# A four-layer decoder step: gate chain moved beside the value units, pooling weights in four ring units, throwaway products in two waits

## The chip, the cores and the metric

The kernel runs on one core of one Trainium2 chip. The metric is the device time of one launch in microseconds (us). Before the change it is 1626.18 us, the median of three runs (1625.86 to 1628.54).

## What is computed

One inference step of a trunk of four layers over 256 prompt tokens and 8 x 8 sample tokens, so 320 columns (`NT`) in all; the model width is 1024, held as 8 tiles (`KT`) of 128 channels. Each layer has a token mixer and a gated feed-forward part (ConvFFN), each behind an RMSNorm, with residual adds. The reference, cut:

```python
for i in range(DEPTH):                 # 4 layers, kind = i % 4
    h = rmsnorm(x, norm_mix_g[i])
    # 0 chunk_mlp | 1 multiscale_pool | 2 conformer_conv | 3 gated_deltanet
    x = x + y
    x = x + conv_ffn(rmsnorm(x, norm_ffn_g[i]), ...)

def multiscale_pool(...):              # layer 1
    # trailing mean over 2/4/8/16 positions minus the token, four channel groups
    y = einsum('btgc,gcd->btgd', pooled, w_grp).reshape(...) * scale   # four 256x256 maps
def conformer_conv(...):               # layer 2
    z = a * sigmoid(gt); z = causal_dwconv(z)
    z = silu(layernorm(z + b_dw)); return z @ w_pw2 + b_pw2
def gated_deltanet(...):               # layer 3
    qkv = silu(causal_dwconv(h @ w_qkv)); q, k = l2norm(q), l2norm(k)
    beta = sigmoid(ab[..., :8])
    g = -exp(a_log) * softplus(ab[..., 8:] + dt_bias)   # the gate chain
    # cumulative sums of g in chunks of 64, their exponentials, then the chunked delta rule
    gate = silu(h @ w_g)
```

## The kernel before

The kernel is written engine by engine, with an order of its own on each and semaphores between them. Nothing is scheduled by a program: the order in the code is the order on the engine.

**The weight ring.** Weights come in "units": for one output tile, up to 8 blocks of 128x128. SyncE's queue loads unit `u` into `raw[u % 4]` (`load`); ScalarE rounds it to `whi` (`split_hi`, often called two units early through `ahead`); GpSimd subtracts to get `wlo` in two halves (`split_lo`, semaphores `half_ready` and `lo_ready`); TensorE makes three products for each block (`unit`: high by high, high by low of the activations, low by high, lines 770 to 772) into one PSUM bank; VectorE evicts it and raises `evac`. The activations have a high part (`Gh`, `Hh`, by ScalarE) and a low part (`Gl`, `Hl`, by VectorE). Units are counted through the whole kernel (`START`), and slot and semaphore values follow from the number.

**Layer 1, pooling** (the stretch from about 360 to 402 us of the span). When layer 0's last output tile is done, TensorE turns the normalised tokens (`turn_x`), sums the squares (`column_sums`, `norm_stat`), ScalarE takes roots, and VectorE scales twelve band matrices (lines 1921 to 1923) and takes the reciprocal `R` (line 1926). Then comes a loop over the 8 tiles: TensorE pools tile `m + 2` with band products in plain fp32 (`pool_tile`, lines 864 to 868, bank `mixb[m % 2]`), ScalarE and VectorE split it into `Hh` and `Hl` (lines 1464 and 1932), TensorE runs unit `m` (two blocks), VectorE adds it into `X` (line 1942) and makes `Gl` and the running sum of squares `ssq` (`residual`, lines 1730 and 1740), ScalarE makes `Gh` and `sq` (lines 1294 and 1296). `pool_states` on GpSimd writes a new state from `R` and `Gf`. `Gf` shares its memory with `Gh`, so ScalarE may write `Gh` only after it. The pooling weights are 8 units of two blocks (`b_grp`), one for each output tile. The up-projection (`f_up`) follows, whose first unit needs `Gh` and `Gl` of all 8 tiles.

**Layer 2, conformer.** Behind the convolution a LayerNorm stands alone on the path: sums of squares on TensorE (line 1004), root, reciprocal, then Silu and the split of each tile (lines 1506, 1282, 1723), and only then the units of `c_pw2`.

**Layer 3, gated DeltaNet.** Four small units (`d_ab`) give the gates' inputs `AB`, 16 units `d_qk` the queries and keys, 16 units `d_vg` values and output gates by turns (`vg_half` handles two units on ScalarE and VectorE). The gate chain (Sigmoid, Exp, Ln on ScalarE, lines 1558 to 1563; a turn on TensorE; a masked product for the cumulative sum; a turn back; more exponentials; columns) is threaded through these by three counters, `ab_v`, `ab_a` and `ab_t` (of VectorE, ScalarE and TensorE). `l2_sum` (line 1023) sums the squares of one head's queries or keys. Unit 4 of `d_qk` is rounded by ScalarE inside `qk_body(0)`, behind the Silu of unit 0.

## Time and profile before

| | |
|---|---|
| median of 3 runs | 1626.18 us |
| the profiled execution: time, span | 1627.81 us, 1626.1 us |
| TensorE busy | 1560.9 us (96% of the span) |
| GpSimd, VectorE, ScalarE busy | 1058.5, 811.0, 712.8 us |
| mean granted TensorE clock | 0.983 of full |
| the chain that ended last, by engine | TensorE 90%, VectorE 5%, ScalarE 2% |

The span is the time from the first to the last instruction. Times below are microseconds from its start. The granted clock of TensorE is 1.00 at 2.4 GHz and 0.50 at 1.2 GHz. TensorE is busy almost always, so what counts is where it waits and where its clock is at the lower level.

### The profile page before, as it was taken

The numbers are of one execution on the slowest core, as the hardware profiler recorded it, in microseconds if no ns is written. First come the engines' busy times: TensorE is split into PE (matmuls) and PEld (weight loads), VectorE is DVE, ScalarE is ACT, GpSimd is POOL, SyncE is SP. The second block draws the span as 40 slices with busy tenths as digits, with TensorE's granted clock in tenths as the row PEclk, the third lists the DMA queues.
The fourth block names the chain that finished last, engine by engine and source line by source line (L and its number), as shares of the span: only waits on it lengthen the run. The fifth ranks groups of instructions, "written<-read, shape, count | busy, mean of one in ns | idle before, by whom it ended". The sixth has DMA issues, their size and how long they took to land.

```text
span 1626.1 us, 32573 instructions
## 1 busy us (share of the span) xinstructions
PE 1560.9 (96%) x10386; PEld 1507.1 (93%) x10386; DVE 811.0 (50%) x1782; ACT 712.8 (44%) x1364; POOL 1058.5 (65%) x994
## 2 busy tenths in 40 slices
PE   5999999999999999998999999899999999999997
PEld 5999999998999998885999999899888888999997
DVE  3355555016555414877555531465667776555402
ACT  5555444444444434224644434546434333544432
POOL 5557887754777678541777767666655556777674
PEclk9999999997999999999999999999999999999999
DMA  5434444542444655220455545544412224444353
GB/s 191 128 113 161 146 146 158 143 114 95 151 153 155 153 149 165 68 78 26 138 165 165 157 120 148 166 130 130 138 37 85 87 89 152 142 154 153 116 153 107
DMA packets 87740, 212.47 MB, mean 131 GB/s; under 512 B 25488, under 2 KB 33200, under 8 KB 87536
## 3 DMA queue, kind: packets, MB, share of 16 engines
q1 hardware_dynamic: 87664, 211.49, 42.4%
q8 instruction: 43, 0.70, 0.2%
q14 instruction: 33, 0.27, 0.1%
HBM read 201.80 MB, written 9.66 MB: 130 GB/s over the span
## 4 chain that ended last, share of the span: by engine, by line
PE 90%; DVE 5%; ACT 2%; issue 1%; DMA 1%; POOL 1%; DVEq 0%; SPq 0%; POOLq 0%; ACTq 0%
PE bank L770 25%; PE bank L771 25%; PE bank L772 25%; PE bank L982 4%; PE bank L1115 1%; PE bank L1137 1%; PE bank L1126 1%; DVE ssq L1740 1%; PE bank L1175 1%; PE bank L1023 1%; ACT Gh L1294 0%; DMA raw<-in_a_in 0%; DMA fst<-in_d_st 0%; PE bank L1205 0%; DVE Gl L1730 0%
## 5 line engine op out<-in xcount | busy, mean ns | idle before, releaser
L574 POOL TENSOR_TENSOR wlo<-raw,whi 128x512 fp32r<-128x512 f32 (+3 forms) x404 | 463.4, 1147 | 422.9 <-ACT whi L1259 389.1
L770 PE MATMUL bank<-Gh,whi 128*128 128x320 f32 x1928 | 605.7, 314 | 23.8 <-DVE Gl L1730 18.6
L771 PE MATMUL bank<-Gl,whi 128*128 128x320 f32 x1928 | 598.0, 310 | 0.0
L772 PE MATMUL bank<-Gh,wlo 128*128 128x320 f32 x1928 | 598.0, 310 | 0.0
L576 POOL TENSOR_TENSOR wlo<-raw,whi 128x512 fp32r<-128x512 f32 (+2 forms) x404 | 480.6, 1190 | 0.0
L1259 ACT ACTIVATE whi<-raw 128x1024 fp32r<-128x1024 f32 (+3 forms) x404 | 375.6, 947 | 53.1 <-PE bank L772 42.8
L770 PEld LDWEIGHTS bank<-Gh,whi 128*128 128x128 f32 x1928 | 363.8, 189 | 28.2 <-issue 18.2
L771 PEld LDWEIGHTS bank<-Gl,whi 128*128 128x128 f32 x1928 | 364.2, 189 | 1.5
L772 PEld LDWEIGHTS bank<-Gh,wlo 128*128 128x128 f32 x1928 | 363.9, 189 | 0.0
L770 PE MATMUL bank<-Hh,whi 128*128 128x320 f32 x912 | 286.8, 314 | 8.3 <-DVE Hl L1723 6.3
L771 PE MATMUL bank<-Hl,whi 128*128 128x320 f32 x912 | 283.8, 311 | 0.0
L772 PE MATMUL bank<-Hh,wlo 128*128 128x320 f32 x912 | 283.8, 311 | 0.0
L770 PEld LDWEIGHTS bank<-Hh,whi 128*128 128x128 f32 x912 | 172.6, 189 | 11.9 <-issue 6.6
L1328 ACT ACTIVATE bank<-bank,par 128x336 f32<-128x336 f32 x88 | 45.3, 515 | 308.3 <-DVE bank L1769 308.3
L771 PEld LDWEIGHTS bank<-Hl,whi 128*128 128x128 f32 x912 | 173.1, 190 | 0.1
L772 PEld LDWEIGHTS bank<-Hh,wlo 128*128 128x128 f32 x912 | 173.0, 190 | 0.0
L1803 DVE TENSOR_TENSOR X<-bank,X 128x320 f32<-128x320 f32 (+1 forms) x32 | 15.7, 492 | 245.5 <-PE bank L772 245.5
L1759 DVE TENSOR_TENSOR fpad<-bank,R 128x256 f32<-128x256 f32 x88 | 37.4, 425 | 179.2 <-PE bank L772 179.1
L1294 ACT ACTIVATE Gh<-X,par 128x320 fp32r<-128x320 f32 (+1 forms) x56 | 31.5, 562 | 125.2 <-DVE X L1803 76.9
L1794 DVE TENSOR_TENSOR tmp<-bank,R 128x320 f32<-128x320 f32 x88 | 43.2, 491 | 55.1 <-PE bank L772 55.1
L1730 DVE SCALAR_TENSOR_TENSOR Gl<-X,par,Gh 128x320 fp32r<-128x320 f32 (+1 forms) x56 | 40.4, 722 | 47.3 <-ACT Gh L1294 47.3
L1764 DVE TENSOR_SCALAR bank<-fpad,par 128x336 f32<-128x336 f32 x88 | 50.3, 571 | 21.9 <-DVE fpad L1760 21.6
(336 smaller groups left out, 1810.5 us busy)
## 6 DMA issues: line engine op xcount, KB each, us to landing
raw<-in_f_up SPq DMA_DIRECT2D x176, 512.0 KB, 3.4
raw<-in_f_down SPq DMA_DIRECT2D x64, 384.0 KB, 3.2
raw<-in_f_down SPq DMA_DIRECT2D x64, 320.0 KB, 3.2
raw<-in_c_pw SPq DMA_DIRECT2D x24, 512.0 KB, 3.6
raw<-in_a_in SPq DMA_DIRECT2D x16, 512.0 KB, 3.6
raw<-in_d_qk SPq DMA_DIRECT2D x16, 512.0 KB, 4.1
raw<-in_d_vg SPq DMA_DIRECT2D x16, 512.0 KB, 3.6
raw<-in_a_out SPq DMA_DIRECT2D x8, 512.0 KB, 3.5
```

The source lines that it names most:

```text
L574: pool.tensor_tensor(wlo[k][:, 0:half], raw[k][:, 0:half], whi[k][:, 0:half].bitcast(F32), ALU.subtract).then_inc(half_ready, 1)
L576: pool.tensor_tensor(wlo[k][:, half:w], raw[k][:, half:w], whi[k][:, half:w].bitcast(F32), ALU.subtract).then_inc(lo_ready, 1)
L770: nc.tensor.matmul(dst, wh, h, start=start and n == 0, stop=False)
L771: nc.tensor.matmul(dst, wh, lo, start=False, stop=False)
L772: ins = nc.tensor.matmul(dst, wl, h, start=False, stop=stop and end and n == len(tiles) - 1)
L982: ins = nc.tensor.matmul(mixb[i][:, 0:NT], diag[i][:, n * P:(n + 1) * P], windows(i, CONVW - PETAPS[m] + n), start=n == 0, stop=n == PETAP ...
L1259: nc.scalar.activation(whi[k][:, 0:w], raw[k][:, 0:w], ACT.Copy).then_inc(hi_ready, 1)
L1328: nc.scalar.activation(mixb[i][:, 0:FW - 2], mixb[i][:, 0:FW - 2], ACT.Silu, bias=col("f", j * 4 + (l * FT * 4 + 3))).then_inc(sil_ready, 1)
L1730: vec.scalar_tensor_tensor(out=tile_of(Gl, m), in0=tile_of(X, m), scalar=col("gain", m + e * KT), in1=tile_of(Gh, m).bitcast(F32), op0=ALU ...
L1759: S.mark(vec.tensor_tensor(fp[:, 2:at], prompt(acc[2 * i]), prompt(R), ALU.mult))
L1764: S.mark(vec.tensor_scalar(ft[:, 0:n], fp[:, 0:n], col("f", w), None, ALU.mult))
L1794: vec.tensor_tensor(tmp[i][:, :], acc[2 * i + 1][:, 0:NT], R[:, :], ALU.mult).then_inc(evac, 1)
```

## The change

Four edits, of which the first three lie in different layers:

1. Pooling weights in four units of four blocks. Unit `u0 + m // 2` serves tiles `m` and `m + 1` (`skip` picks the half); even tiles count on new semaphores `grp_done` and `grp_evac`. ScalarE rounds units 2 and 3 right after the root, GpSimd splits all four ahead of `pool_states`, and ScalarE rounds the first two `f_up` units (128x1024) inside the pooling loop, behind tiles 1 and 3. VectorE inverts only the last 79 columns of `R`, the only ones read.
2. Throwaway products: `fill(n)` issues n products of 128x320 into `acc[0]`, never read. 8 stand ahead of `column_sums`, 8 behind `norm_stat(2)`.
3. 32 more stand in the conformer behind the sums of squares, ahead of `c_pw2`.
4. The gate chain's ScalarE, VectorE and TensorE steps move out of the `d_qk` part and into the `d_vg` part, and the stores of its rows on SyncE's queue move behind the last four `d_vg` loads.

```diff
-                             [("b_grp", 8, 2 * P)],
+                             [("b_grp", 4, 4 * P)],
...
-                    gdn_stores()
                     for k in range(SLOTS):
                         load(name, l, 3, k)
+                    gdn_stores()
...
                     for k in range(4):
-                        if k == 2:
-                            pool_states()
                         split_lo(u0 + k, k, w)
-                    first = 1
+                    pool_states()
+                    continue
...
+            def fill(n):
+
+                h = tile_of(Hh, FT - 1)
+                for _ in range(n):
+                    nc.tensor.matmul(acc[0][:, 0:NT], h[:, 0:P], h, start=True, stop=True)
...
                 turn_x(KT - 2)
+                pe.wait_ge(evac, START["b_grp", 1] - 4)
+                fill(8)
                 column_sums()
                 turn_x(KT - 1)
                 norm_stat(2)
+                fill(8)
...
-                    pe.wait_ge(evac, u0 + m - 2)
-                    unit(u0 + m, m % 4, Hh, Hl, acc[m % 4][:, 0:NT], (m // 2 * 2, m // 2 * 2 + 1),
-                         ready=(h_ready, htile(1, False)))
+                    if m >= 4:
+                        pe.wait_ge(grp_evac if m % 2 == 0 else evac, m // 2 - 1 + m % 2 * u0)
+                    unit(u0 + m // 2, m // 2, Hh, Hl, acc[m % 4][:, 0:NT], (m // 2 * 2, m // 2 * 2 + 1),
+                         ready=(h_ready, htile(1, False)), skip=m % 2 * 2, done=grp_done if m % 2 == 0 else unit_done)
...
+                pe.wait_ge(z_ready, KT)
+                fill(32)
                 out_phase("c_pw2", 2, lambda m: range(KT))
...
+                for k in (2, 3):
+                    split_hi(u0 + k, 16 * (u0 // 4 + 1), k, 4 * P)
                 pooled_hi(0)
                 pooled_hi(1)
-                act.wait_ge(pool_state, 2)
                 for m in range(KT):
                     if m + 2 < KT:
                         pooled_hi(m + 2)
-                    ahead(u0, 0, m, 0)
-                    residual(3, m, m % 2, evac, u0 + m + 1)
+                    if m == 0:
+                        act.wait_ge(pool_state, 2)
+                    residual(3, m, m % 2, grp_evac if m % 2 == 0 else evac, m // 2 + 1 + m % 2 * u0)
+                    if m in (1, 3):
+                        split_hi(u0 + 4 + m // 2, 16 * ((u0 + 4) // 4 + 1), m // 2, UNIT)
...
                 qk_history(1, 1, 1)
-                act.wait_ge(consts, ZEROS)
-                act.wait_ge(ab_v, 1)
-                nc.scalar.activation(RW[0:32, 0:NT], AB[0:32, 0:NT], ACT.Sigmoid).then_inc(ab_a, 1)
-                act.wait_ge(ab_v, 2)
-                nc.scalar.activation(KD[:, 0:NT], KD[:, 0:NT], ACT.Exp, scale=-1.0).then_inc(ab_a, 1)
...
                 qk_body(0, True)
-                act.wait_ge(ab_t, 1)
...
                 vg_half(0, 0)
+                act.wait_ge(ab_v, 2)
+                nc.scalar.activation(KD[:, 0:NT], KD[:, 0:NT], ACT.Exp, scale=-1.0).then_inc(ab_a, 1)
+                nc.scalar.activation(dc[:, 0:1], col("d_al"), ACT.Exp).then_inc(ab_a, 1)
+                act.wait_ge(ab_a, 1)
+                nc.scalar.activation(KD[:, 0:NT], KD[:, 0:NT], ACT.Ln, bias=ones[:, 0:1]).then_inc(ab_a, 1)
+                vg_half(0, 1)
+                vg_half(1, 0)
+                act.wait_ge(ab_t, 1)
...
-                vec.reciprocal(R[:, :], sd[:, :]).then_inc(r_ready, 1)
+                vec.reciprocal(R[:, SEQ - 15:NT], sd[:, SEQ - 15:NT]).then_inc(r_ready, 1)
```

How the order changes is shown at three places. The first is TensorE at the head of the pooling layer, behind the turn of tile 6 (which reads `Gf`): `ssq` and `ones` are the column sums and the norm, `M` the band products. The changed kernel's rows:

```order
L845 MATMUL bank<-ident,Gf 128x128
L846 MATMUL bank<-ident,Gf 128x128
L847 MATMUL bank<-ident,Gf 64x128
L860 MATMUL bank<-Hh 128x320 x8
L865 MATMUL bank<-ones,ssq 128x1
L866 MATMUL bank<-ones,ssq 128x1
L867 MATMUL bank<-ones,ssq 64x1
```

```order
L794 MATMUL bank<-ssq,ones 128x320
L860 MATMUL bank<-Hh 128x320 x8
L878 MATMUL bank<-M 128x128
```

The rows of line 860 are new; nothing else moved here.

The second is GpSimd in the pooling layer: lines 574 and 576 are the two halves of `split_lo`, 686 to 695 `pool_states`. Before:

```order
L574 TENSOR_TENSOR wlo<-raw,whi 128x128
L576 TENSOR_TENSOR wlo<-raw,whi 128x128
L686 TENSOR_TENSOR M<-Gf,R 128x8x15
L690 TENSOR_TENSOR M<-Gf,R 128x8x8 x8
L695 COPY M<-M 128x8x7 x8
L574 TENSOR_TENSOR wlo<-raw,whi 128x128
L576 TENSOR_TENSOR wlo<-raw,whi 128x128
```

Now (lines 583 and 585 are the halves):

```order
L583 TENSOR_TENSOR wlo<-raw,whi 128x256
L585 TENSOR_TENSOR wlo<-raw,whi 128x256
L583 TENSOR_TENSOR wlo<-raw,whi 128x256
L585 TENSOR_TENSOR wlo<-raw,whi 128x256
L695 TENSOR_TENSOR M<-Gf,R 128x8x15
L699 TENSOR_TENSOR M<-Gf,R 128x8x8 x8
L704 COPY M<-M 128x8x7 x8
```

Every pooling weight is split ahead of the states, and the next split behind them is that of the first `f_up` unit.

The third is ScalarE at the head of the DeltaNet layer, from the two history copies on: line 1543 is the Silu of unit 0, line 1259 the rounding of unit 4, line 1521 the square that `l2_sum` waits for. Before:

```order
L1525 ACTIVATE fpad<-fst 128x8x3 x2
L1558 ACT_TABLE_LOAD
L1558 ACTIVATE Hl_spare<-Hh_spare 32x320
L1560 ACT_TABLE_LOAD
L1560 ACTIVATE Hl_spare<-Hl_spare 128x320
L1561 ACTIVATE M<-par 128x1
L1563 ACT_TABLE_LOAD
L1563 ACTIVATE Hl_spare<-Hl_spare,ones 128x320
L1543 ACT_TABLE_LOAD
L1543 ACTIVATE M<-bank 128x256
```

Now:

```order
L1543 ACTIVATE fpad<-fst 128x8x3 x2
L1561 ACT_TABLE_LOAD
L1561 ACTIVATE M<-bank 128x256
L1562 ACTIVATE M<-bank 128x64
L1564 ACTIVATE fnew<-fpad 128x27
L1543 ACTIVATE fpad<-fst 128x8x3
L1273 ACTIVATE whi<-raw 128x1024
L1539 ACTIVATE sq<-M 128x320
```

Seven rows with three table loads are gone from this place. They stand in the `d_vg` part now, where ScalarE has nine table loads in place of four.

## Rows read from the trace of the kernel before

**Rows 1.** The page: busy time, share of the span and instructions of each engine.

```profile
PE 1560.9 (96%) x10386; PEld 1507.1 (93%) x10386; DVE 811.0 (50%) x1782; ACT 712.8 (44%) x1364; POOL 1058.5 (65%) x994
```

**Rows 2.** Waits of TensorE, whole span: line, waited for, total us, times, longest.

```profile
PE bank L1023 <- ACT sq L1521: 3.5, 1, 3.5
PE bank L770 <- POOL wlo L574: 2.3, 1, 2.3
```

**Rows 3.** Windows: stretch, length, busy of PE, PEld, DVE, ACT, POOL, clock, DMA.

```profile
300.00:349.00 49.00, 49.00 (x339) 48.98 (x338) 4.70 (x10) 20.51 (x38) 35.87 (x40) 1.00 0.53 146
...
364.00:365.00 1.00, 0.20 (x1) 0.00 (x0) 0.40 (x3) 1.00 (x8) 0.00 (x0) 0.92 0.00 0
...
370.00:380.00 10.00, 10.00 (x40) 9.41 (x40) 3.36 (x7) 3.00 (x8) 5.07 (x20) 0.50 0.05 13
```

**Rows 4.** Timeline of VectorE in the pooling layer: start, duration, instruction, idle before.

```profile
367.07 2.14 DVE L1926 RECIPROCAL R<-sd 128x320 f32<-128x320 f32 x1
...
375.13 0.55 DVE L1942 SCALAR_TENSOR_TENSOR X<-bank,par,X 128x320 f32<-128x320 f32 x1 [0.88 <-PE bank L772]
...
387.47 0.55 DVE L1942 SCALAR_TENSOR_TENSOR X<-bank,par,X 128x320 f32<-128x320 f32 x1 [0.94 <-PE bank L772]
...
390.43 0.55 DVE L1942 SCALAR_TENSOR_TENSOR X<-bank,par,X 128x320 f32<-128x320 f32 x1
...
392.88 0.54 DVE L1942 SCALAR_TENSOR_TENSOR X<-bank,par,X 128x320 f32<-128x320 f32 x1
...
394.52 0.48 DVE L1740 TENSOR_TENSOR ssq<-ssq,sq 128x320 f32<-128x320 f32 x1
394.92 0.54 DVE L1942 SCALAR_TENSOR_TENSOR X<-bank,par,X 128x320 f32<-128x320 f32 x1
...
397.02 1.58 DVE L1740 TENSOR_TENSOR ssq<-ssq,sq 128x320 f32<-128x320 f32 x1
398.52 0.54 DVE L1942 SCALAR_TENSOR_TENSOR X<-bank,par,X 128x320 f32<-128x320 f32 x1
```

**Rows 5.** Timeline of TensorE and GpSimd from the first band product on.

```profile
365.61 0.77 PE L864 MATMUL bank<-M 128*128 128x128 f32 x2 [1.41 <-DVE M L1923]
...
396.71 1.54 POOL L576 TENSOR_TENSOR wlo<-raw,whi 128x512 fp32r<-128x512 f32 x1
...
401.40 0.42 PE L770 MATMUL bank<-Gh,whi 128*128 128x320 f32 x1 [1.09 <-DVE Gl L1730]
```

**Rows 6.** Timeline of TensorE at the conformer's norm.

```profile
754.85 5.62 PE L1004 MATMUL bank<-sq,ones 128*128 128x320 f32 x16 [1.08 <-ACT sq L1498]
766.03 0.60 PE L770 MATMUL bank<-Hh,whi 128*128 128x320 f32 x1 [5.55 <-DVE Hl L1723]
...
773.34 0.42 PE L770 MATMUL bank<-Hh,whi 128*128 128x320 f32 x1 [0.35 <-DVE Hl L1723]
```

**Rows 7.** Timelines at the gate chain: ScalarE, VectorE, GpSimd, TensorE.

```profile
1045.61 1.28 ACT L1558 ACT_TABLE_LOAD   x1 [1.64 <-DVE Hh_spare L2051]
1046.90 0.47 ACT L1558 ACTIVATE Hl_spare<-Hh_spare 32x320 f32<-32x320 f32 x1
...
1051.14 1.28 ACT L1543 ACT_TABLE_LOAD   x1
...
1047.17 1.81 DVE L2069 SCALAR_TENSOR_TENSOR bank<-fpad,par,bank 128x344 f32<-128x344 f32 x3
...
1054.26 1.27 POOL L574 TENSOR_TENSOR wlo<-raw,whi 128x512 fp32r<-128x512 f32 x1 [8.92 <-ACT whi L1259]
...
1054.52 1.44 PE L1023 MATMUL bank<-ones,sq 128*128 128x1 f32 x6 [3.52 <-ACT sq L1521]
...
1061.81 0.72 PE L1023 MATMUL bank<-ones,sq 128*128 128x1 f32 x6
```

**Rows 8.** Windows at the gate chain, columns as in the third group.

```profile
1055.00:1065.00 10.00, 10.00 (x54) 10.00 (x55) 6.83 (x15) 5.88 (x16) 7.17 (x7) 0.69 0.49 152
```

**Rows 9.** ScalarE by line, 1112 to 1169 us: count, busy, mean ns, idle before.

```profile
L1585 ACT ACTIVATE VT<-bank 128x256 f32<-128x256 f32 x8 | 3.1, 384 | 26.1 <-DVE bank L2069 26.1
```

More of the change, by code:

```diff
@@ L467, in _ @@
                     sp.dma_start(bsb, t["a_bs"].partition_broadcast(P)).then_inc(mix_in, 16)
+                if name == "b_grp":
+                    for k in range(SLOTS):
+                        load(name, l, 0, k)
+                    continue
                 if name == "d_ab":
@@ L757, in _, with unit @@
         def _(pe):
-            def unit(u, k, hh, hl, dst, tiles, start=True, stop=True, ready=None, end=True, skip=0):
+            def unit(u, k, hh, hl, dst, tiles, start=True, stop=True, ready=None, end=True, skip=0, done=unit_done):
                 pe.wait_ge(hi_ready, u + 1)
@@ L773, in unit @@
                 if end:
-                    ins.then_inc(unit_done, 1)
+                    ins.then_inc(done, 1)
             def in_unit(u, k, ready=None):
@@ L946, in _ @@
                 norm_stat(2)
+                fill(8)
                 u0 = START["b_grp", 1]
+                pe.wait_ge(evac, u0)
                 pool_tile(0)
@@ L1036, in _ @@
                         l2_sum(0, 0)
-                for k in range(4):
-                    in_unit(u0 + 4 + k, k)
-                    l2_sum(k + 1, (k + 1) % 2)
-                    if k == 0:
+                with pe.Fori(1, 4) as b:
+                    for k in range(4):
+                        in_unit(b * 4 + (u0 + k), k)
+                        l2_sum(b * 4 + (k - 3), (k + 1) % 2)
+                u0 = START["d_vg", 3]
+                for k in range(16):
+                    in_unit(u0 + k, k % 4)
+                    if k < 3:
+                        l2_sum(13 + k, (k + 1) % 2)
+                    if k == 5:
                         pe.wait_ge(consts, ZEROS)
@@ L1049, in _ @@
                         ins.then_inc(ab_t, 1)
-                with pe.Fori(2, 4) as b:
-                    for k in range(4):
-                        in_unit(b * 4 + (u0 + k), k)
-                        l2_sum(b * 4 + (k - 3), (k + 1) % 2)
-                u0 = START["d_vg", 3]
-                for k in range(8):
-                    in_unit(u0 + k, k % 4)
-                    if k < 3:
-                        l2_sum(13 + k, (k + 1) % 2)
-                    if k == 3:
+                    if k == 11:
                         pe.wait_ge(ab_v, RW_READY)
@@ L1062, in _ @@
                         turn(mixb[2], RW).then_inc(ab_t, 1)
-                    if k == 6:
                         pe.wait_ge(ab_v, RN_READY)
                         turn(mixb[0], rnc, w=16).then_inc(ab_t, 1)
-                with pe.Fori(2, 4) as b:
-                    for k in range(4):
-                        in_unit(b * 4 + (u0 + k), k)
+                pe.wait_ge(ab_v, ROWS_READY)
+                pe.wait_ge(ab_a, COLS_READY)
                 for i in range(1, 6):
@@ L1073, in _ @@
                 pe.wait_ge(qk_ready, 24)
-                pe.wait_ge(ab_v, ROWS_READY)
-                pe.wait_ge(ab_a, 10)
                 def gdn_pair(b):
@@ L1607, in _ @@
                 nc.scalar.activation(rs[:, :, 1], ns[:, :, 1], ACT.Sqrt, bias=eps[:, 0:1]).then_inc(ab_a, 1)
-                vg_half(1, 0)
+                vg_half(2, 0)
+                act.wait_ge(ab_v, RW_READY)
+                nc.scalar.activation(RW[EG:EG + 32, 0:NT], G1[EG:EG + 32, 0:NT], ACT.Exp).then_inc(ab_a, 1)
+                nc.scalar.activation(RW[KDEC:KDEC + 32, 0:NT], KD[KDEC:KDEC + 32, 0:NT], ACT.Exp).then_inc(ab_a, 1)
+                vg_half(2, 1)
                 act.wait_ge(ab_t, 3)
@@ L2118, in _ @@
                                          c3[:, :, C_EG:C_EG + HEADS], ALU.mult))
[L2119 to L2128 removed]
+                vg_half(3, 1)
                 dve.wait_ge(rows_stored, 48)
```

81 lines of the change are left out of this document (38 added, 43 removed).

## The prediction

> **What bounds the kernel now.** I read the page first: TensorE is busy 96% of the span [rows 1], and its three products for each weight block are most of that. The change takes none of these away, so a gain can only come from where TensorE waits or from where its clock is at the lower level. The list of TensorE's waits comes next. It is short: the longest single ones that the change touches are 3.5 us for a square of ScalarE in the DeltaNet layer and 2.3 us for a late split behind the pooling layer [rows 2]. Then I looked for the clock, in windows. In a dense stretch it is 1.00, and 339 products take 49.00 us, so one comes each 0.145 us. In the pooling layer it falls between 364 and 365 us and is 0.50 (1.2 GHz) from 370 to 380 [rows 3]. Ahead of the fall TensorE was busy for 0.20 us of 1.00 [rows 3]. It falls again at the gate chain, where 1055 to 1065 has a mean of 0.69 [rows 8], behind a wait of 3.52 us [rows 7]. Last, the timelines of VectorE in the pooling layer and of ScalarE at the gate chain show who paces these two places.
>
> **The pooling layer.** TensorE starts the band products at 365.61 [rows 5]. VectorE adds tile 0 into X at 375.13 and tile 3 at 387.47, so a tile takes 12.34 / 3 = 4.11 us while TensorE is at 0.50 and busy throughout. Then the clock is back and the steps are shorter: tile 4 at 390.43, tile 5 at 392.88, tile 6 at 394.92 [rows 4]. That is 2.45 us with a pooled tile to split between, 2.04 us without, and there VectorE's own work sets the pace. Tile 7 comes only at 398.52, because a sum of squares that takes 0.48 us elsewhere took 1.58 us [rows 4] beside a split of GpSimd of 1.54 us [rows 5]. The first up-projection unit starts its last tile at 401.40 [rows 5].
>
> The throwaway products: 8 x 0.145 = 1.2 us, twice. The first 8 run while TensorE would wait for the last sum of squares, the second 8 while VectorE scales the bands; TensorE's idle time ahead of 365.61 is 1.41 us [rows 5], so they are hidden but for some 0.1 us. Without that cover they would cost 2.4 us. What they buy is the clock. From the trace alone I can't exclude that it falls all the same, since TensorE at full rate still waits for VectorE between the band products, so both ends are kept: nothing, and the whole of it.
>
> With the clock at 1.00 VectorE becomes the pace. The reciprocal is cut from 320 to 79 columns: 2.14 us becomes about 0.5 [rows 4], and it ends near 367.6. From there I count two pooled tiles split (0.5 us each), one more tile pooled and unit 0: tile 0 into X at about 371.3. Bounds: half of the 9.5 us from 365.61 to 375.13 gives 370.4; nothing gained gives 375.13. Then five steps of 2.45 and two of 2.04, 16.3 us: tile 7 at 387.6 if nothing disturbs.
>
> Two things disturb. GpSimd now splits units 2 and 3 (four halves of 128x256, by half of the 1.27 us of a 128x512 half [rows 7] about 0.65 us each) while VectorE scales bands, and `pool_states`, for which ScalarE must wait ahead of the first `Gh`, comes behind them. And it splits two `f_up` units, four halves of 1.27 us, inside the loop. The slow sum of squares shows the price of one meeting: 1.58 - 0.48 = 1.1 us. Zero to four meetings are 0 to 4.4 us. The page "SBUF — State Buffer", section "Who interferes with whom", of the Trainium skill says that a VectorE instruction with two SBUF inputs and a GpSimd instruction that reads SBUF exclude each other for the whole instruction. By this rule the four `f_up` halves would each stop VectorE once, and the sum of the pooling layer would be some 2 us poorer than mine; the one slow row agrees with it.
>
> I take 2 us of disturbance: tile 7 at about 389.5, 9.0 us earlier. Behind it no split is queued any more, since the two `f_up` units are done, so the last `Gl` isn't slowed: from tile 7's sum to TensorE's last tile was 401.40 - 398.52 = 2.9 us and becomes about 2. The 2.3 us wait for the late split [rows 2] lies inside this stretch and isn't counted again. Together **-9.5 us**, between -6.5 (four meetings) and -11.5. The wider loads and the halved number of units cost nothing by themselves: the weights arrive behind layer 0's last tiles, under TensorE's work, and without that cover a step would wait a few microseconds once.
>
> **The conformer.** The last sum of squares ends at 754.85 + 5.62 = 760.5, the first `c_pw2` product starts at 766.03 [rows 6]. 32 x 0.145 = 4.6 us fits into these 5.5. But the first unit waits tile by tile for the split of its input: at 773.34 TensorE still waited 0.35 us for it, with the clock already back [rows 6]. So a faster clock ends nothing earlier: **0 us**, between -0.5 and, with the fill at the lower level (9.2 us), +3.
>
> **The gate chain.** ScalarE loads a table at 1045.61, and works through Sigmoid, Exp and Ln to the Silu load at 1051.14 [rows 7]. The taps of unit 0, which this Silu waits for, were done by 1047.17 + 1.81 = 1048.98 [rows 7]. With the chain gone the Silu load starts there, 2.16 us earlier, and so does all behind it: the rounding of unit 4, its split on GpSimd (1054.26, now 1052.1, first half done 1053.4) and the square (TensorE 1054.52, now 1052.4) [rows 7]. TensorE, idle since 1051.0 (1054.52 - 3.52), starts unit 4 at about 1053.4. At full clock 24 products take 3.5 us, to 1056.9; before, that unit ended at 1061.81 [rows 7], as half of it all ran at 1.2 GHz [rows 8]. Gain **-4.9 us** if the clock holds across the shorter gap; -2.1 us, the shift alone, if it falls as before. I take the first: the gap shrinks from 3.5 us idle plus 1.4 us of one-column products to 2.4 us in all.
>
> The chain's own work lies now beside the `d_vg` units. ScalarE's idle time there is 26.1 us over eight halves, 3.3 each [rows 9]. The chain adds, in its worst half, two table loads of 1.28 us, an Exp and a Ln of about 0.5 us each (the Sigmoid is 0.47 [rows 7]), and one load back to Silu: 4.9 us, once. The halves later on get a load and a load back each. Each half is 7.0 us of TensorE (48 x 0.145), and a rounding is called for a unit or more ahead of its use; a lateness of 1.6 us (4.9 - 3.3) stays under that. So 0 us. Queued behind ScalarE's waits for `ab_v` and `ab_t` are the next rounding and so GpSimd's split; VectorE's and TensorE's steps of the chain stand a unit or two behind what they need. The row stores wait later on SyncE's queue and hold back only the first `d_out` loads and the row loads, which also wait for the last `d_vg` split. TensorE's turns and masked products are the same as before, only elsewhere.
>
> A table load takes 1.28 us in the row, and the Sigmoid starts at 1046.90, right behind it [rows 7]. The page "ScalarE: Activation LUTs", section "What ACT_TABLE_LOAD costs", of the Trainium skill adds a drain of about 1.38 us to each switch, 2.66 us in all. By that figure, an estimate, the worst half would be 4.1 us longer and the rounding of a value unit could be late; the row shows no such gap.
>
> **Sum.** -9.5 + 0 - 4.9 = -14.4 us against the profiled execution, 1627.8 us (span 1626.1): 1613.4. That execution is 1.6 us above the median of the three runs, which themselves lie 2.7 us apart, so the median should come at 1611.8: **1612 us**.
>
> **Rivals.**
> 1. *The clock falls at the gate chain all the same.* For it: the gap is still 2.4 us, most of it idle. Against: the falls in the trace had longer ones. Gain 9.5 + 2.1 = 11.6 us: 1614.6. Chance 0.15.
> 2. *The throwaway products don't hold the clock in the pooling layer.* For it: during 370 to 380 TensorE was busy all the time with just this work, and the clock did not come back. Against: after it had come back, this work kept it. The gain there shrinks to the late split and the undisturbed end, 2.3 + 1: 1627.8 - 1.6 - 3.3 - 4.9 = 1618. With both falls 1620.8. Chance 0.15.
> 3. *GpSimd and VectorE hardly meet.* Pooling gives 11.5 us or more: 1610 and below. Chance 0.12.
> 4. *The other side: ScalarE, beside the value units, makes their roundings late.* One mechanism: nine table loads in place of four there, each with its wait, delay `split_hi` for the next unit. It decides when a half is later than the unit or so of lead (3.5 us): four halves late by 4 us each would be 16 us, above the 14.4 gained, so 1628. Against: ScalarE idles 3.3 us a half, and 7.0 us of TensorE cover it. By the drain that the Trainium skill names ("ScalarE: Activation LUTs", section "What ACT_TABLE_LOAD costs") it would come nearer. Chance 0.04.
> 5. *No effect*: the gaps close but others open, chance 0.03.
>
> **How the numbers follow.** My forecast, 1610 to 1614, has 0.51. The range from 1608 to 1619 takes in rivals 1 and most of 2 and 3, and leaves out some 0.15 to 0.2. About 0.2% (3.3 us) is what a measurement can tell from no change. Faster by more than that: all but rivals 4, 5 and a remnant, 0.94; same 0.03; slower 0.03.
>
> **What would show it.** Right: a clock of 1.00 from 361 to 390; tile 0 into X near 371 to 372 and a step of 2.45 us; TensorE's last tile of the first `f_up` unit near 392; the conformer's first unit ending when it did, relative to the root; the Silu's table load right behind unit 0's last tap; about 6 us from TensorE's halt to the end of unit 4, where it was 1061.8 - 1051.0 = 10.8; no new wait of TensorE on `whi` or `wlo` among the value units. Wrong: steps of 4.1 us in the pooling layer, a clock of 0.50 behind the gate chain's place, or many VectorE instructions over 1 us among the pooling loop.

## The result and the profile after

The changed kernel took **1620.34 us** (median of 20 runs, 1615.07 to 1626.15); the kernel before, run beside it, took 1626.3 us (20 runs, 1621.58 to 1631.29). The ratio is 0.9969, 95% interval 0.9956 to 0.9982: faster by 0.3%, which is 5 us (3 to 7; the two medians lie 6.0 apart) where 14.4 were forecast. The time lies outside the range of 1608 to 1619.

The profiled execution of the changed kernel took 1619.79 us. TensorE is as busy as before [rows 1]; the columns of this line are busy time, share of the span, instructions:

```profile
PE 1560.0 (96%) x10434; PEld 1506.8 (93%) x10434; DVE 811.1 (50%) x1782; ACT 714.2 (44%) x1362; POOL 1056.6 (65%) x986
```

**The pooling layer.** The windows, columns as in [rows 3]:

```profile
364.00:365.00 1.00, 1.00 (x8) 0.84 (x7) 0.17 (x2) 1.00 (x7) 0.00 (x0) 1.00 0.05 20
366.00:370.00 4.00, 2.79 (x20) 2.45 (x20) 4.00 (x11) 1.65 (x4) 2.88 (x4) 1.00 0.25 68
370.00:380.00 10.00, 9.49 (x38) 9.05 (x39) 3.63 (x9) 2.10 (x5) 4.04 (x17) 0.52 0.24 78
```

The throwaway products hold the clock where it was 0.92 before, and it stays at 1.00 (2.4 GHz) up to 370 us. Then it is 0.52, as before. What came between shows in the timelines of VectorE, GpSimd and TensorE:

```profile
366.30 0.28 DVE L1938 TENSOR_SCALAR M<-M 128x144 f32<-128x144 f32 x1
366.50 0.74 DVE L1939 TENSOR_SCALAR M<-M 128x128 f32<-128x128 f32 x1
367.17 0.73 DVE L1940 TENSOR_SCALAR M<-M 64x64 f32<-64x64 f32 x1
367.82 0.80 DVE L1938 TENSOR_SCALAR M<-M 128x144 f32<-128x144 f32 x1
368.54 0.75 DVE L1939 TENSOR_SCALAR M<-M 128x128 f32<-128x128 f32 x1
369.22 0.24 DVE L1940 TENSOR_SCALAR M<-M 64x64 f32<-64x64 f32 x1
369.38 0.64 DVE L1943 RECIPROCAL R<-sd 128x79 f32<-128x79 f32 x1
...
375.00 0.55 DVE L1959 SCALAR_TENSOR_TENSOR X<-bank,par,X 128x320 f32<-128x320 f32 x1 [0.94 <-PE bank L780]
```

```profile
366.33 0.83 POOL L583 TENSOR_TENSOR wlo<-raw,whi 128x256 fp32r<-128x256 f32 x1 [6.34 <-ACT whi L1273]
367.13 0.72 POOL L585 TENSOR_TENSOR wlo<-raw,whi 128x256 fp32r<-128x256 f32 x1
367.81 0.72 POOL L583 TENSOR_TENSOR wlo<-raw,whi 128x256 fp32r<-128x256 f32 x1
368.50 0.72 POOL L585 TENSOR_TENSOR wlo<-raw,whi 128x256 fp32r<-128x256 f32 x1
```

```profile
370.51 0.77 PE L878 MATMUL bank<-M 128*128 128x128 f32 x2 [1.72 <-DVE Hl L1949]
...
391.73 0.60 PE L778 MATMUL bank<-Hh,whi 128*128 128x320 f32 x1 [2.30 <-DVE Hl L1949]
```

While GpSimd splits ring units 2 and 3, four scalings of the bands take 0.73 to 0.80 us; their neighbours take 0.24 to 0.28. So the 1.5 us that the short reciprocal saves (0.64 for 2.14 us [rows 4]) are lost ahead of it, TensorE stands 1.72 us in front of the first `Hl`, and behind that gap its products last 0.77 us instead of 0.46. Tile 0 reaches X at 375.00; before it was 375.13 [rows 4]. The second gap of 2.30 us stands ahead of the last two tiles' units. From tile 0 to tile 7 it is 20.59 us (375.00 to 395.59), in steps of 4.1 us, then 3.0 to 3.2, then twice 2.0; the forecast had five of 2.45 and two of 2.04, and 2 us of disturbance.

**The gate chain.** Timelines of ScalarE, VectorE and TensorE:

```profile
1042.56 1.28 ACT L1561 ACT_TABLE_LOAD   x1
1047.95 0.38 ACT L1561 ACTIVATE M<-bank 128x256 f32<-128x256 f32 x1 [4.11 <-DVE bank L2086]
```

```profile
1046.11 1.81 DVE L2086 SCALAR_TENSOR_TENSOR bank<-fpad,par,bank 128x344 f32<-128x344 f32 x3
```

```profile
1050.04 0.83 PE L1044 MATMUL bank<-ones,sq 128*128 128x1 f32 x6
1051.20 0.38 PE L778 MATMUL bank<-Gh,whi 128*128 128x320 f32 x1 [0.33 <-POOL wlo L583]
1054.79 0.72 PE L1044 MATMUL bank<-ones,sq 128*128 128x1 f32 x6
```

Silu's table load has gone ahead of its wait: it ran at 1042.56 while ScalarE idled, and Silu started 0.03 us behind the last tap (1046.11 + 1.81 = 1047.92). The clock is 1.00 from 1047 to 1057. The norm's products start at 1035.97 before and at 1034.90 after, so unit 4's end (1061.81 [rows 7], now 1054.79) came 25.84 us behind them and comes 19.89 us behind: 5.95 us.

Behind it, ScalarE by line beside the value units (1105 to 1162 us; count, busy, mean ns, idle before):

```profile
L1593 ACT ACT_TABLE_LOAD x4 | 5.1, 1283 | 0.1
L1593 ACT ACTIVATE VT<-bank 128x256 f32<-128x256 f32 x8 | 3.1, 384 | 18.1 <-DVE bank L2086 18.1
```

Its idle time fell from 26.1 [rows 9] to 18.1 us and never ran out.

**The conformer**, TensorE:

```profile
759.00 5.10 PE L860 MATMUL bank<-Hh 128*128 128x320 f32 x32
764.96 0.39 PE L778 MATMUL bank<-Hh,whi 128*128 128x320 f32 x1 [0.86 <-DVE Hl L1740]
...
772.27 0.42 PE L778 MATMUL bank<-Hh,whi 128*128 128x320 f32 x1 [0.34 <-DVE Hl L1740]
```

The fill fits into the wait, the clock stays up, and each tile of the first unit still waits for its split: the first product starts 1.07 us earlier than in [rows 6], just what the norm behind it (1035.97 to 1034.90) was early by. The pooling layer had gained 3.0 us; it began 0.34 us later here, and 1.5 us are lost again on the way, in a part that the change doesn't touch, where this execution's clock is at half for 3.4 us from 640 us on and that of the kernel before is not.

### The profile page after: what moved, and what is told of

The parts are those of the page before. It is cut to its first block, busy times and chain, and to the rows that moved or that the text cites. A ratio compares the mean times of both kernels' runs of the same rounds, so it can differ in the third digit from the quotient of the medians.

```text
span 1618.1 us, 32598 instructions
## 1 busy us (share of the span) xinstructions
PE 1560.0 (96%) x10434; PEld 1506.8 (93%) x10434; DVE 811.1 (50%) x1782; ACT 714.2 (44%) x1362; POOL 1056.6 (65%) x986
## 4 chain that ended last, share of the span: by engine, by line
PE 89%; DVE 5%; ACT 2%; issue 2%; DMA 1%; POOL 1%; DVEq 0%; SPq 0%; POOLq 0%; ACTq 0%
PE bank L778 25%; PE bank L779 25%; PE bank L780 25%; PE bank L1001 4%; PE bank L1129 1%; PE bank L1151 1%; PE bank L1140 1%; DVE ssq L1757 1%; PE bank L1189 1%; PE bank L1044 1%; DMA raw<-in_a_in 0%; DMA fst<-in_d_st 0%; ACT Gh L1308 0%; PE bank L1219 0%; PE bank L1207 0%
## 5 line engine op out<-in xcount | busy, mean ns | idle before, releaser
L778 PE MATMUL bank<-Gh,whi 128*128 128x320 f32 x1928 | 605.7, 314 | 21.2 <-DVE Gl L1747 18.1
```

The lines of the kernel that those rows point to most:

```text
L778: nc.tensor.matmul(dst, wh, h, start=start and n == 0, stop=False)
```

## The experiments

One number is read from every profile below: the **pooling stretch**, from the first product of the norm ahead of the pooling layer to that of the next norm, 363.50 to 401.96 = 38.46 us before, 363.84 to 399.32 = 35.48 us after. The **gate stretch** goes likewise from the norm's products at 1035.97 to the first turn of a row in the DeltaNet at 1178.80: 142.83 us, and 136.71 after. Clock: mean granted clock from 370 to 380 us. "Gap": whether TensorE stands, for 1.26 to 1.72 us, ahead of the third band tile; a dash where its clock was already down there and it did not stand.

```
profile                        pooling  clock  gap   gate
kernel before                   38.46   0.50   -    142.83
kernel before, second           33.19   0.71   -    142.48
kernel before, third            33.14   0.67   -    142.82
gate chain only                 35.38   0.50   -    136.67
conformer's products only       35.49   0.50   -    143.52
short reciprocal only           38.52   0.50   -    142.91
8 + 8 products only             34.57   0.53   yes  140.42
changed kernel                  35.48   0.52   yes  136.71
changed kernel, second          33.19   0.71   yes  139.42
changed kernel, third           33.35   0.83   yes  136.76
pooling part only               31.96   0.83   yes  142.89
no throwaway products           35.51   0.50   -    136.71
states ahead of units 2, 3      31.98   1.00   no   136.69
12 products in the gap          30.58   1.00   no   136.78
12 and 14 products              30.39   1.00   no   136.77
states first, 14 products       30.82   1.00   no   136.79
same, rounding moved            31.93   1.00   no   136.82
same, copies first              29.31   1.00   no   139.23
```

**The two halves of the change, each alone.** The first moves the gate chain and the two groups of transfers that go with it; the second is the rest of the diff: the ring units, the short reciprocal and the 8 and 8 products, all in the pooling layer, and the 32 products in the conformer.

> The kernel before with the gate chain alone moved beside the value units (with the order of two groups of transfers that goes with it); the pooling layer, its ring units and the throwaway products stay out. Theory: the two parts of the change are independent, and the gate chain brought 7.0 us in the profile of the changed kernel, so this one comes to 1626.3 - 7.0 = 1619.3 us, with the stretch from the third norm's products to the first norm behind the pooling layer still 38.5 us long. Rival A: the move is worth the 4.9 us forecast and the rest of the 7.0 was one low stretch of the clock fewer in the DeltaNet, that varies from execution to execution: 1621.4 us. Rival B: the gate chain loses its gain without the other edits: within 0.2% of 1626.3 us.

1620.05 us (12 runs), ratio 0.9964, 0.9943 to 0.9985. The time lies between the theory's 1619.3 and rival A's 1621.4, and the interval holds both. From the norm's products to the next norm's (1034.94 to 1377.00) it is 7.05 us shorter than before (1035.97 to 1385.08), as the theory has it; 6.16 of these lie in the gate stretch, more than rival A's 4.9, and the other 0.9 behind it. The pooling stretch, whose code is that of before, is 35.38 and not the 38.5 that I expected.

> The kernel before with all of the change except the gate chain: pooling layer in four ring units, the weights' rounding inside it, both places of throwaway products. Theory: the pooling layer brings the 3.0 us of the profile of the changed kernel and the conformer nothing, 1626.3 - 3.0 = 1623.3 us. Rival A: the profiled execution of the changed kernel was an unlucky one there (two gaps of TensorE), and the layer is worth 5 to 9 us in most executions: 1617 to 1621 us. Rival B: the 1.6 us lost between 634 and 801 us belong to this part as well, and it is worth 1.4 us: 1624.9 us.

1625.53 us (12 runs, one of which took 3055.48 us and is left out of the ratio), ratio 0.9992, 0.9973 to 1.0011: no difference that can be told, although this profile's stretch is 31.96 us. The median fits rival B best; the profile fits rival A. One profile of this layer doesn't stand for the runs.

**Second and third profiles of both kernels, unchanged.**

> The kernel before once more, unchanged, for a second profile of it. The old pooling code has shown a stretch of 38.5 us (in the kernel before) and of 35.4 us (beside the moved gate chain), with the clock at half for 23.9 and 20.5 us. Theory (the same instructions fall into one or the other by how long the clock stays down, so the forecast measured from an unlucky execution): 35.4 us here, or another value than 38.5. Rival (38.5 us is what the kernel before has each time, and the moved gate chain shortened the pooling layer in some way): 38.5 us again.

> The kernel before, a third profile. Theory (the clock's fall in the pooling layer has another length in each execution): a stretch between 33 and 38.5 us, and a time that follows the low stretches. Rival (38.5 us was the rule and 33.2 us of the second profile the exception): above 38 us.

> The changed kernel once more, unchanged, for a second profile of it. Its pooling code has shown 35.5 us (twice, with and without the throwaway products) and 32.0 us (without the moved gate chain). Theory: 32.0 or 35.5 us, decided by how long the clock stays down behind the gap at the first pooled tile, and nothing else in the layer differs by more than 0.1 us. Rival: always 35.5 with the gate chain moved.

> The changed kernel, a third profile. Theory: its pooling stretch also moves, between 32.0 and 35.5 us, with the gap of 1.7 us at the first pooled tile there each time. Rival (the changed kernel's own value is 35.5 us and 33.2 the exception): 35.5 us.

The kernel before: 33.19 and 33.14 us (whole runs 1621.59 and 1622.50). The changed one: 33.19 and 33.35 us (1618.14 and 1616.74). Window of the second profile of the kernel before, and its VectorE:

```profile
370.00:380.00 10.00, 10.00 (x53) 9.45 (x54) 4.80 (x11) 4.32 (x11) 5.04 (x19) 0.71 0.12 30
```

```profile
374.34 0.55 DVE L1942 SCALAR_TENSOR_TENSOR X<-bank,par,X 128x320 f32<-128x320 f32 x1 [0.88 <-PE bank L772]
377.38 0.55 DVE L1942 SCALAR_TENSOR_TENSOR X<-bank,par,X 128x320 f32<-128x320 f32 x1
379.84 0.54 DVE L1942 SCALAR_TENSOR_TENSOR X<-bank,par,X 128x320 f32<-128x320 f32 x1
```

The tiles are the same and the work is the same, but the clock comes back at about 376 us instead of 389, and from tile 1 on a step is 2.45 us, not 4.11. So the steps of 4.11 us were how that execution went. The theory that the stretch moves from execution to execution holds, and the rivals fall; my two fixed values for the changed kernel, 32.0 or 35.5 and nothing between, were wrong.

**The short reciprocal alone.**

```diff
-                vec.reciprocal(R[:, :], sd[:, :]).then_inc(r_ready, 1)
+                vec.reciprocal(R[:, SEQ - 15:NT], sd[:, SEQ - 15:NT]).then_inc(r_ready, 1)
```

> The kernel before with the reciprocal over 79 columns in place of 320 and nothing else. Theory (in the old layer TensorE at half clock sets the pace from the first band product on, and the 2.14 us reciprocal lies in front of it only once): the reciprocal takes 0.64 us, the low half of the first pooled tile comes 1.5 us earlier, and of this 1 to 1.5 us is left at X of tile 0, which lay 11.6 us behind the norm's products in the kernel before (375.13 - 363.50): 10.1 to 10.6 us. Rival A (TensorE's own work at half clock, not the reciprocal, is what tile 0 waits for): 11.6 us again. Rival B (with the gap gone the clock stays up): 8 us, and steps of 2.5 us.

```profile
367.47 0.63 DVE L1926 RECIPROCAL R<-sd 128x79 f32<-128x79 f32 x1
375.52 0.55 DVE L1942 SCALAR_TENSOR_TENSOR X<-bank,par,X 128x320 f32<-128x320 f32 x1 [0.88 <-PE bank L772]
```

Rival A: the norm's products start at 363.90, so tile 0 comes 11.62 us behind them; it was 11.63. At half clock TensorE's own work is the pace, and 1.5 us of VectorE are worth nothing there.

**The throwaway products, taken out of the changed kernel; and alone in the kernel before.**

```diff
-                fill(8)
                 column_sums()
                 turn_x(KT - 1)
                 norm_stat(2)
-                fill(8)
...
-                fill(32)
```

> The changed kernel without any throwaway product (neither 8 and 8 ahead of the pooling layer nor 32 in the conformer). Theory: the products held the clock only to 370.7 us, where the gap in front of the first pooled tile dropped it, and what they saved is the time of two groups of products at half clock: 1 to 2 us in the pooling stretch (35.5 to about 37), nothing in the conformer, although the clock falls there again at 764 us: 1621.3 to 1622.3 us against 1620.3. Rival A: they save nothing since the gap comes anyway: 1620.3 us with the stretch at 35.5. Rival B: they are all of the 3.0 us: 1623.3 us with the stretch at 38.5.

1621.12 us (12 runs), ratio 0.9980, 0.9960 to 0.9999; stretch 35.51 us. In the profile it is rival A, while the times don't tell it from the theory. One profile decides nothing here, since those of the layer with the products run from 31.96 to 35.48 us: what the products alone save isn't shown.

> The kernel before with one thing added: 8 throwaway products ahead of the column sums of the pooling layer and 8 behind the norm's products, as in the changed kernel; eight ring units, 320-column reciprocal, roundings as before. In the two executions profiled with the old pooling code (the kernel before and the gate chain alone) its stretch was 38.5 and 35.4 us long, and the clock at half for 23.9 and 20.5 us of it. Theory (the products hold the clock only up to the next gap): the clock is at 1.00 until the 2.1 us reciprocal, at half behind it, and the stretch 34 to 37 us: 1625 us, within 0.2% of before. Rival A (the products alone give what the whole pooling edit gives): stretch 32 us, 1621 us. Rival B (they take the time they last): 38 us, 1627 us or more.

1627.14 us (12 runs), ratio 1.0000, 0.9983 to 1.0017. The clock is 0.96 from 360 to 370 and 0.53 behind, TensorE stands 1.26 us ahead of the third band tile, and the stretch is 34.57 us: the theory.

> The kernel before with the 32 throwaway products in the conformer and nothing else. In profiles without them the clock was at half for 6.8 to 10.2 us behind 758 to 764 us, in those with them for 0 to 6.8 us. Theory (the products shorten the fall, and the first unit waits for its tiles mostly anyway): the stretch from the norm behind the first large block to that behind the conformer is 165.75 us, against 165.76 and 166.05 in the two profiles of the kernel before: nothing to 0.3 us. Rival (they delay the first unit where they run at half clock): 166.5 us or more with the clock low at 760 us.

One run, 1626.50 us. From the norm behind the first large block to that behind the conformer it is 168.01 us, not 165.75: the theory missed. But 167.94 us stand in the gate chain's kernel and 167.93 in the kernel with the 8 + 8 products only, neither with these 32, and 167.30 in the changed kernel both with them and without. In each of these the clock is low for 3.4 us at 638 to 643 us, far ahead of the conformer; where it isn't, as in the changed kernel's second profile, the stretch is 165.77. So at least 1.5 of the 2.3 us are not theirs; the rest may be. What the products do is delay the fall: all seven profiles without them show the clock at half for 6.8 to 10.2 us from 758 to 774 us, of eleven with them six show none and five 3.4 to 6.8 us, behind the fill, among the waits tile by tile. Where the clock is up at 640 us, this part is 165.75 to 166.05 us without the products, 165.75 to 165.77 with them and no fall, and 166.00 to 166.71 with them and a fall: none shows a gain, and four of the eight show 0.25 to 1 us of loss.

**The meeting of GpSimd and VectorE taken away.**

```diff
-                    for k in range(4):
+                    for k in range(2):
                         split_lo(u0 + k, k, w)
                     pool_states()
+                    for k in range(2, 4):
+                        split_lo(u0 + k, k, w)
```

> The changed kernel with GpSimd rounding ring units 0 and 1 only before the pooling states are made, and units 2 and 3 behind them. GpSimd then stands still while VectorE scales the bands. Theory (GpSimd's halves met VectorE's scalings, made them 0.73 to 0.80 us instead of 0.24 to 0.28, so that TensorE stood 1.7 us at 368.8 and lost its clock): the four scalings are back at 0.24 to 0.28 us, the first band product that waits starts about 1.7 us earlier, the clock stays at 1.00 behind it, and the stretch of the pooling layer falls from 35.5 to 32 to 33 us: 1617.0 to 1617.8 us. Rival A (the band products are too sparse, the clock falls with no gap): scalings short, but clock at half from about 371 us on and a stretch of 34 to 35 us: 1619 to 1620 us. Rival B (the pooling states, 1.5 us each, now meet VectorE's subtractions, and the low halves of units 2 and 3 come late for their tiles): stretch 36 us or more, 1621 us or more.

1615.49 us (12 runs), ratio 0.9939, 0.9918 to 0.9959; stretch 31.98 us. VectorE:

```profile
366.17 0.27 DVE L1941 TENSOR_SCALAR M<-M 128x128 f32<-128x128 f32 x1
366.37 0.24 DVE L1942 TENSOR_SCALAR M<-M 64x64 f32<-64x64 f32 x1
366.53 0.28 DVE L1940 TENSOR_SCALAR M<-M 128x144 f32<-128x144 f32 x1
...
370.97 0.55 DVE L1961 SCALAR_TENSOR_TENSOR X<-bank,par,X 128x320 f32<-128x320 f32 x1
372.20 2.77 DVE L1749 SCALAR_TENSOR_TENSOR Gl<-X,par,Gh 128x320 fp32r<-128x320 f32 x1 [0.68 <-ACT Gh L1310]
```

GpSimd beside the last of these:

```profile
371.82 0.73 POOL L583 TENSOR_TENSOR wlo<-raw,whi 128x256 fp32r<-128x256 f32 x1
372.51 0.74 POOL L585 TENSOR_TENSOR wlo<-raw,whi 128x256 fp32r<-128x256 f32 x1
373.21 0.72 POOL L583 TENSOR_TENSOR wlo<-raw,whi 128x256 fp32r<-128x256 f32 x1
373.89 0.72 POOL L585 TENSOR_TENSOR wlo<-raw,whi 128x256 fp32r<-128x256 f32 x1
```

TensorE and the clock:

```profile
370.00:380.00 10.00, 9.02 (x63) 8.08 (x62) 6.90 (x11) 4.47 (x10) 6.50 (x16) 1.00 0.34 105
```

The scalings are short, the gap is gone, the clock is 1.00, and tile 0 comes 7.46 us behind the norm's products (11.16 in the changed kernel; the forecast's 371.3 was 7.8). Rival A falls: these products are not too sparse to hold the clock. The meeting has moved to `Gl`, 2.77 us for 0.55: it ends only behind the four halves of units 2 and 3, and about 2 us are lost there.

**The gap filled, the meeting left.**

```diff
                 pool_tile(0)
                 pool_tile(1)
+                fill(12)
                 for m in range(KT):
```

> The changed kernel with 12 more throwaway products (1.8 us at full clock) ahead of the first unit of the pooling layer, where TensorE stood 1.7 us for the low half of the first pooled tile. The meeting of GpSimd and VectorE stays. Theory (the meeting costs 1.8 us itself, and the gap that it opens costs the clock as well): the clock stays at 1.00 through 370 to 382 us, and the stretch falls from 35.5 to 33 us, still 1 us over the kernel without the meeting: 1617.5 to 1618.5 us. Rival A (the clock falls there for a lack of work, gap or not): no change, 1620.3 us. Rival B (the added products delay the first unit): stretch 36 to 37 us, 1621 us or more.

1618.17 us (6 runs), ratio 0.9948, 0.9929 to 0.9966.

```profile
370.00:380.00 10.00, 10.00 (x74) 9.39 (x72) 5.62 (x12) 5.12 (x11) 5.87 (x18) 1.00 0.17 56
```

The theory, and more than it: the stretch is 30.58 us with the scalings as slow as in the changed kernel. (The profiled execution is the fastest of the six, 1612.54 us; by the times this kernel and the one with the states first, 1615.49 us, aren't told apart.) Tile 0 comes 9.22 us behind the norm's products, for 7.46 without the meeting: the meeting alone costs 1.8 us at tile 0. All four profiles of the new layer with throwaway products and the gap have a clock of 0.52 to 0.83 here, the six in which the gap is closed, in either of two ways, have 1.00.

**The second gap, and two moves of roundings.** The first is added to the kernel with the states first, the second and the third each to this first one; the last adds both groups of products to the changed kernel.

```diff
+                    if m == 6:
+                        fill(14, 2)
```

> The kernel with the pooling states ahead of ring units 2 and 3, with 14 throwaway products (2.1 us at full clock) ahead of the unit of the seventh tile, where TensorE stood 2.3 us in every profile of the new layer. Theory (that gap drops the clock for 6.8 us of half speed, which catches the first large unit, worth some 1.5 to 2 us): the clock stays at 1.00 from 386 to 394 us, the stretch falls from 32.0 to 30 to 31 us, 1613.5 to 1614.5 us against 1615.5. Rival A (VectorE sets the pace to the last tile, TensorE catches up at half clock within its idle time): the clock stays up and the time does not move, 1615.5 us. Rival B: the products delay the last units by 1 us or more, 1616.5 us.

1615.22 us (6 runs), ratio 0.9932, 0.9910 to 0.9953. The clock is 1.00 from 360 to 398 us and the stretch 30.82, 1.2 us less; the medians, 1615.49 and 1615.22, don't show it. This profile's span, 1617.5 us, is long because the clock was at half for 10.2 us in the DeltaNet, from 1277 us on (211.9 us from the gate stretch to the last norm, 205.4 to 207.0 in most others).

> The same kernel as the last, and ScalarE's rounding of the two large units moved from between the tiles' residuals to behind the evacuation of the pooled tile, where ScalarE waits 1.0 to 1.7 us for X. Theory (the 1.04 us rounding delays the pooled tile's upper half and with it every second step): steps of X of 3.2 us become 2.5 to 2.7 us, stretch 1 to 1.3 us shorter than without the move, about 1612.5 us. Rival (the steps are VectorE's, held by GpSimd's halves of the same units wherever they fall): steps of 3.0 us, no gain.

1616.89 us (6 runs), ratio 0.9942, 0.9924 to 0.9961. Neither: the steps are 2.4 and 3.9 us in turn, together 6.3 us where 3.2 and 3.0 made 6.2, the clock fell at 382 us behind a gap of 1.56, and the stretch is 31.93. What one step gains the next one pays.

```diff
+                for b in range(NB):
+                    ins = pool.tensor_copy(new[:, :, 15 + 15 * b:22 + 15 * b], old[:, :, b, 8:15])
+                ins.then_inc(pool_state, 1)
                 pool.wait_ge(r_ready, 1)
```

> The kernel with the pooling states ahead of ring units 2 and 3 and with 14 throwaway products ahead of the seventh tile's unit, and GpSimd's copies of the old states (1.46 us) now made before it waits for the reciprocal. Theory (GpSimd's work behind the reciprocal held VectorE's first Gl for 2.77 us instead of 0.55, and X of tile 1 came 4.5 us behind tile 0): everything on GpSimd there ends 1.4 us earlier, Gl takes about 1.4 us, the step from tile 0 to 1 falls to 3.1 us, and the stretch from 30.8 to 29.4 us, 1613.8 us. Rival A (the copies now meet the scalings of the bands as the roundings did in the changed kernel): scalings of 0.7 us and more, X of tile 0 later by 1 us or more, no gain. Rival B (Gl waits for one instruction of GpSimd after the other whatever their number): 2.7 us again.

```profile
370.47 0.55 DVE L1963 SCALAR_TENSOR_TENSOR X<-bank,par,X 128x320 f32<-128x320 f32 x1
371.70 0.69 DVE L1751 SCALAR_TENSOR_TENSOR Gl<-X,par,Gh 128x320 fp32r<-128x320 f32 x1 [0.68 <-ACT Gh L1312]
372.32 0.86 DVE L1758 COPY ssq<-sq 128x320 f32<-128x320 f32 x1
373.10 0.48 DVE L1953 TENSOR_TENSOR Hl<-bank,Hh 128x320 fp32r<-128x320 f32 x1
373.50 0.53 DVE L1963 SCALAR_TENSOR_TENSOR X<-bank,par,X 128x320 f32<-128x320 f32 x1
```

**1614.42 us** (6 runs), ratio 0.9931, 0.9908 to 0.9953: the lowest median here, and faster than the changed kernel, whose interval of 0.9956 to 0.9982 lies above this one. It isn't told from the kernel that it was made from (0.9932) or from the one with the states first (0.9939). In the profile it is the theory: tile 1 comes 3.03 us behind tile 0 (4.55 with the states first), the stretch is 29.31 us; `Gl` takes 0.69 us, less than the 1.4 expected.

> The changed kernel with 12 throwaway products ahead of the first pooling unit and 14 ahead of the seventh, GpSimd's order as in the changed kernel. Theory (with both gaps covered no fall is left in the layer): clock 1.00 throughout, stretch 30.6 us or a little less, 1616 us or less, with less spread from run to run than the changed kernel has. Rival (14 products ahead of the seventh unit cost as much as the clock that they keep): stretch 31 us or more, as long as with the first 12 alone or longer, 1618 us.

1617.73 us (9 runs), ratio 0.9947, 0.9930 to 0.9964, stretch 30.39 us, clock 1.00 throughout: the theory's stretch, and not its 1616 us; by the times the second fill is worth nothing that shows (1618.17 without it). The loop, ScalarE and VectorE:

```profile
376.12 1.04 ACT L1276 ACTIVATE whi<-raw 128x1024 fp32r<-128x1024 f32 x1
377.07 0.41 ACT L1481 ACTIVATE Hh<-bank 128x320 fp32r<-128x320 f32 x1
...
379.10 1.10 DVE L1750 SCALAR_TENSOR_TENSOR Gl<-X,par,Gh 128x320 fp32r<-128x320 f32 x1 [0.63 <-ACT Gh L1311]
```

ScalarE rounds a large unit ahead of the pooled tile, and the step to the next tile's X is 3.21 us (374.72 to 377.93). The unit's halves on GpSimd then hold `Gl` (1.10 us for 0.55), and the step behind is 2.99. So it goes twice. Of the 2.5 us by which this loop (18.84) exceeds the forecast's undisturbed 16.3, only 1.1 are meetings with GpSimd; the rest is ScalarE's.

## Why the prediction was wrong

**The mis-sized step is the pooling layer: -9.5 us was forecast, and it is worth about -1.6.** The five profiles of the old layer without throwaway products in it and with its long reciprocal have a mean stretch of 35.1 us (38.46, 33.19, 33.14, 35.38, 35.49), the four of the new layer as changed 33.5 (35.48, 33.19, 33.35, 31.96). With such a spread the difference is known to about 1.2 us (the standard error of the two means). The part alone was 0.9992 of before, 0.9973 to 1.0011, which holds 1.6 us and excludes 9.5. Of the missing 7.9 us, the first two terms with that uncertainty:

- *3.3 us weren't there.* "A tile takes 4.11 us" was read from the one of the three profiles in which the clock stayed low longest: 38.46 against a mean of 35.1. In the other two the loop from tile 0 to tile 7 took 18.46 and 18.53 us without any change, no longer than the 18.8 of the new layer with both gaps filled: the loop had nothing to give there.
- *3.1 us went with the clock.* "What they buy is the clock" held as far as 370 us and not beyond: the gap of 1.72 us dropped it again (33.5 us on average, 30.39 with both gaps filled).
- *1.1 us went to the meeting of GpSimd and VectorE*: 30.39 us with it, 29.31 without. Tile 0 comes 1.8 us earlier without it, and the loop gives 0.7 back. I allowed 2 us for meetings, but put them into the loop only. That `split_lo` lies beside the scalings I had written down, and not priced. The same section of the Trainium skill that the prediction cites ("SBUF — State Buffer", "Who interferes with whom") names, beside instructions with two SBUF inputs, also copies and `tensor_scalar` in a mode with two ports. I used only the first half of it; the scalings (0.74 for 0.27 us) and the copy (0.86 for 0.32) agree with the second.
- 0.4 us are left between 29.31 and the forecast's 38.46 - 9.5 = 28.96.

The price of 1.1 us for one meeting was too high for a single `Gl` (1.08 for 0.55) and far too low for a row of GpSimd's instructions (2.77 for 0.55). That the loop would take 18.2 us from tile 0 to tile 7 came close, 18.79 with the gap filled (19.4 to 20.6 in the changed kernel), but partly by luck: the rounding of the large units on ScalarE, about 0.7 us twice, was no term of it. The sum itself has a slip: 9.0 us up to tile 7 and 0.9 behind it make 9.9, not 9.5, and four meetings in place of 2 us make -7.1, not -6.5. Neither makes up for the missing 7.9 us. With the short reciprocal the step was right in its duration (0.64 us) and worth nothing while the clock is low.

**Rival 2** (the products don't hold the clock, 1618 us, chance 0.15) comes nearest in its result, 1620.3 us. Its reason was wrong: the band work holds the clock when no gap opens.

**The gate chain: -4.9 us forecast, right in its mechanism but for the table load.** In the seven profiles with the old order the gate stretch has a mean of 142.6 us, in the eleven with the new one 137.2: 5.3 us. In the pair first compared it was 6.1, of which 1.28 are a term I didn't have, the table load ahead of the wait. The clock falls there still in two of the eleven (139.4 and 139.2 us), which is rival 1 as an exception. Rival 4 did not come: ScalarE has 18.1 us of idle time left beside the value units. ScalarE goes on 0.01 us behind a load in [rows 7] (1045.61 + 1.28, 1046.90): the drain that the Trainium skill names ("ScalarE: Activation LUTs", "What ACT_TABLE_LOAD costs") does not show in these rows.

**The conformer: 0 forecast, and no gain came**, for the reason given: the first unit waits for its tiles, at either clock. What the forecast's range allowed and its 0 left out is the loss of up to 1 us where the clock falls behind the fill.

**The base.** I took the median of three runs, 1626.2 us, which was sound; I did not ask how far one execution's stretch stands for it. The sum of the measured terms, 1.6 + 5.3 = 6.9 us, lies at the upper end of the 5 us (3 to 7) measured.

## What to carry to other kernels

Where the clock is low in a stretch, one profile gives one draw of its length: take two or three of the same kernel before a tile's time at half clock is called a saving. Throwaway products in a wait held the clock only up to the next gap, so list every gap up to the next dense stretch and what ends it. And before GpSimd's work is moved, lay it beside VectorE's timeline, instructions with one input included.

## What the runs showed of the hardware

- Executions of one kernel differ by up to 14 us, and the mean clock goes along: the kernel before took 1621.77 us at a mean clock of 0.987 and 1635.35 us at 0.977 on one chip. In its three profiles TensorE was at half clock in the pooling layer for 23.9, 10.2 and 10.2 us. In the DeltaNet, from the first turn to the last norm's products, the same work took 205.4 to 207.0 us in fourteen of the profiles, 208.6 and 208.8 in two, and 211.9 in two.
- The dense stretches repeat to 0.05 us: from the norm behind the pooling layer to the next, 234.32 to 234.38 us in all eighteen profiles.
- A VectorE scaling of 128x128 in SBUF takes 0.27 us alone and 0.74 beside GpSimd's 0.72 us subtractions, one for one; an instruction with two SBUF inputs took 2.77 us for 0.55 beside four such subtractions in a row, and 1.10 beside one of 1.29.
